# Moving the decay factors of a chunked linear attention to the head of each level, on one Trainium2 core

## The chip, the cores and the metric

The kernel runs on one core of one Trainium2 chip. A core has engines that each work through a queue of their own in the order in which the program gives it, and meet by semaphores: TensorE (PE, matrix products; PEld is its weight load), VectorE (DVE), ScalarE (ACT), GpSimd (POOL) and SyncE (SP), which here only issues transfers. The metric is device time in microseconds (us) for one execution of the whole program.

## The reference, cut to what matters

The program is two transformer-like blocks for 256 rows of width 1024. The first holds a gated linear attention (GLA) with 4 heads of width 128, in chunks of 64 rows; the change touches this part alone. Inside one chunk it computes

```python
b = jnp.cumsum(gc, axis=2)                      # gc: log of the decay, per row and feature
diff = b[:, :, :, None, :] - b[:, :, None, :, :]
decay = jnp.exp(jnp.where(causal, diff, -jnp.inf))
attn = jnp.einsum("bhid,bhijd,bhjd->bhij", qc, decay, kc)
```

The decay depends on i, j and the feature d, so attn is no plain product of q and k. Beside it the same stage makes the projections of the mixer (u @ w_in) and a depthwise causal convolution over 31 rows. After it come output projections, a mixture of 32 experts, and the second block.

## The kernel before, in words

**The levels.** A pair (i, j) with j < i lies in exactly one block of 2m rows whose halves it straddles, for m = 32, 16, 8, 4, 2, 1 (`LEVELS`). With b at the border between the halves, exp(b_i - b_j) splits into a factor for i and one for j. So attn is made in seven levels, `li` = 0 to 6. Levels 0 to 5 each take these steps, and level 6 is the diagonal, with plain q and k:

- `decays(li)`, VectorE: two subtractions of 128x512 (128 partitions, 512 elements each) write the exponents into one of two buffers, `es[li % 2]`. ScalarE, in its own `decays(li)`, takes the exponential in place.
- `factors(li)`, VectorE: two products write q times decay into `qe` and k times decay into `ke`. For level 0 they are 128x1024, for levels 1 to 5 128x512. They wait for the exponential and for TensorE to have read `qe` and `ke` of the level before (`scores[li - 1, 1]`).
- The scores, TensorE: a wait for `decay_v["k", li]`, which the second product of `factors(li)` raises, and then 16 products of 128x128 (L668) into two PSUM banks.
- The masks, VectorE: two operations (L1382 from level 1 on) move the level's part of the two banks into `attn`.

**What is filled in.** Between the levels, each engine has other work written into its queue, by hand and in the same order on all of them. `rows_ada(7 + li)` (VectorE, levels 0 to 2) copies a bank of the conditioning vector, whose sums are 16 products on TensorE (L570), with 4 or 8 small ones behind them (L582). `advance(name, 1)` takes one 256-wide piece of a projection through the split float32 product: a piece is two halves; for each half ScalarE rounds the weights (w_hi, `ACT.Copy` of 128x1024), VectorE subtracts to get the rest (w_lo, a TENSOR_TENSOR of 128x1024 with output `fine`, listed at L1134), and TensorE makes 24 products of 128x256 (L542; L539 for the pieces of v). `LEVEL_PIECES` gives the pieces of each level, (3, 3, 2, 2, 2, 2, 2). `LEVEL_TAPS`, (4, 5, 5, 5, 5, 4, 3), gives the steps of the convolution, each four operations of 128x256 on VectorE (L1142, the first four at L1139).

**The lag.** The queues of the split product are offset. There are NU = 4 buffers for halves. TensorE, in `advance`, makes a half only when more than 3 are split, so at the end of a level three halves stand split and unmade: `flush(NU - 1)`. ScalarE may round a half only when the one four before it has been made.

TensorE's queue in one level, shortened:

```python
for li in range(7):
    if li < 6:
        e.wait_ge(*decay_v["k", li])
    ...                                  # 16 products, scores[li, 0] and scores[li, 1]
    if li < 3:
        ada_sums(7 + li)
    if li < 4:
        ada_to_mod(6 + li)
    for name in fill[done:done + LEVEL_PIECES[li]]:
        advance(name, 1)
```

This part is not touched. VectorE's queue in one level is, in order: `decays(li + 1)`, the masks of `li`, `factors(li + 1)`, `rows_ada`, the pieces of `li`, the taps of `li`. SyncE's loads of the projections wait for the w_lo of three pieces before. The loads of the first expert weights wait for the last output projection (`out_v["w_out", 3]`). GpSimd waits for `scores[2, 1]` before it copies the rows of an attention bias of the second block within memory.

Helpers hide the caller's line: `tt` is L1134, `ts` L1138 or L1139, `stt` L1142, `act` L1845.

Of the kernel before, what the change touches and what calls it, by code (L numbers as in the profile page):

```python
# [137 lines left out]
def build(nc, T, out, scratch):  # L138
    ctx = ExitStack()
    with ctx:  # L140
# [17 lines left out]
        def shaped(v, *shape):  # L158
            names = "abcd"[:len(shape)]
            return v.rearrange(f"p ({' '.join(names)}) -> p {' '.join(names)}", **dict(zip(names, shape)))  # L160

        def flat(v):
            names = "abcd"[:len(v.shape) - 1]
            return v.rearrange(f"p {' '.join(names)} -> p ({' '.join(names)})")
# [11 lines left out]
        def repeat(v, n):  # L176

            return v.rearrange("p (o m) -> p o m", o=1).to_broadcast([P, n, v.shape[1]])
# [289 lines left out]
        def bank_of(done, label):  # L468
            return banks[held.get((done.name, label), 0)]
# [660 lines left out]
        def vector_program(e):  # L1130
            state = dict(split=0, made=0)

            def tt(o, a, b, f):
                return e.tensor_tensor(o, a, b, f)  # L1134
# [6 lines left out]
            def stt(o, a, s, b, f1, f2):  # L1141
                return e.scalar_tensor_tensor(out=o, in0=a, scalar=s, in1=b, op0=f1, op1=f2)  # L1142
# [74 lines left out]
            def advance(name, n):  # L1217

                for _ in range(n):
                    p = pieces[state["split"] // 2]  # L1220
                    assert p.name == name, (p.name, name)
                    for half in range(2):
                        at = state["split"]
                        hi, lo = (x[:, 0:4 * p.width] for x in w_parts[int(p.n >= PIECES1)][at % NU])
                        e.wait_ge(*w_hi_a[p.n, half])
                        tt(lo, flat(p.slot[:, 4 * half:4 * half + 4, :]), hi.bitcast(F32), ALU.subtract).then_inc(
                            *w_lo_v.up((p.n, half)))
                        state["split"] += 1
                        flush(NU - 1)
# [12 lines left out]
            def rows_ada(j):  # L1242

                e.wait_ge(*ada_sum[2 * j + 1])
                if j >= 2:
                    e.wait_ge(*ada_mod[j - 2])
                e.tensor_copy(aacc[:, j % 2, :], bank_of(ada_row_v, j)[:, :]).then_inc(*ada_row_v.up(j))
# [78 lines left out]
            def decays(li):  # L1326

                m = LEVELS[li]
                n = 1024 // (2 * m)
                b3, o = shaped(bf, n, 2 * m), shaped(es[li % 2], n, 2 * m)  # L1330
                if li == 0:
                    e.wait_ge(*cum[3])
                    e.wait_ge(*row_out[0])
                if li > 1:
                    e.wait_ge(*decay_v["k", li - 2])
                border = b3[:, :, m - 1:m].to_broadcast([P, n, m])
                tt(o[:, :, 0:m], border, b3[:, :, 0:m], ALU.subtract).then_inc(*decay_v.up())
                tt(o[:, :, m:2 * m], b3[:, :, m:2 * m], border, ALU.subtract).then_inc(*decay_v.up(("d", li)))

            def factors(li):  # L1340

                m = LEVELS[li]
                n = 1024 // (2 * m)
                et, qt, kt, qo, ko = (shaped(x, n, 2 * m) for x in (es[li % 2], qf, kf, qe, ke))
                late, early = (slice(m, 2 * m), slice(0, m)) if li else (slice(0, 2 * m), slice(0, 2 * m))
                e.wait_ge(*decay_a["e", li])
                if li:
                    e.wait_ge(*scores[li - 1, 1])
                else:
                    e.wait_ge(*out_a["k", 1])  # L1350
                tt(qo[:, :, late], qt[:, :, late], et[:, :, late], ALU.mult).then_inc(*decay_v.up(("q", li)))
                tt(ko[:, :, early], kt[:, :, early], et[:, :, early], ALU.mult).then_inc(*decay_v.up(("k", li)))

            def conv_taps():
                e.wait_ge(*out_v["a", 1])
                e.wait_ge(*fills["zp"])
                for m in range(4):
                    ts(cacc[:, m, :], zp[:, m, 0:256], col("w_dw", m * 31), ALU.mult, col("b_dw", m), ALU.add).then_inc(
                        *conv.up((m, 0)))
                yield  # L1360
                for j in range(1, 31):
                    for m in range(4):
                        e.wait_ge(*conv[m, j - 1])
                        stt(cacc[:, m, :], zp[:, m, j:j + 256], col("w_dw", m * 31 + j), cacc[:, m, :], ALU.mult, ALU.add).then_inc(
                            *conv.up((m, j) if j < 30 or m < 3 else "taps"))
                    yield

            decays(0)
            factors(0)
            taps = conv_taps()  # L1370
            for li in range(7):
                if li < 5:
                    decays(li + 1)
                mk = repeat(masks[:, li, :], 4)
                for tc in range(2):
                    e.wait_ge(*scores[li, tc])
                    ps = shaped(bank_of(masked, ("ps", li, tc))[:, :], 4, P)
                    if li == 0:
                        tt(attn[:, tc, :, :], ps, mk.bitcast(F32), ALU.mult).then_inc(*masked.up(("ps", li, tc)))
                    else:  # L1380
                        e.wait_ge(*masked["ps", li - 1, tc])
                        e.copy_predicated(attn[:, tc, :, :], mk, ps).then_inc(*masked.up(("ps", li, tc)))  # L1382
                if li < 5:
                    factors(li + 1)
                if li < 3:
                    rows_ada(7 + li)
                for name in fill[done:done + LEVEL_PIECES[li]]:
                    advance(name, 1)
                done += LEVEL_PIECES[li]
                if li == STATES_AT:  # L1390
                    b3 = shaped(bf, 16, 64)
                    e.wait_ge(*decay_v["k", 4])
                    tt(shaped(es[0], 16, 64), b3, b3[:, :, 63:64].to_broadcast([P, 16, 64]), ALU.subtract).then_inc(*decay_v.up("dlast"))
                    e.wait_ge(*decay_a["qb"])
                    tt(flat(qb), qf, eb, ALU.mult).then_inc(*decay_v.up("qb"))
                    e.wait_ge(*decay_a["kd"])
                    e.wait_ge(*scores[5, 1])
                    tt(ke, kf, es[0], ALU.mult).then_inc(*decay_v.up("kd"))
                    e.wait_ge(*decay_a["dec"])
                    for c in range(3):  # L1400
                        for g in range(2):
                            e.wait_ge(*states[c, g])
                            if c:
                                e.wait_ge(*states_out[c - 1, g])
                            for j in range(2):
                                hh = 2 * g + j
                                ps = bank_of(states_out, (c, g))[:, j * 256:j * 256 + 256]
                                if c == 0:
                                    ins = e.tensor_copy(St[:, c, hh, :], ps)
                                else:  # L1410
                                    ins = stt(St[:, c, hh, :], St[:, c - 1, hh, :], dec3[:, hh, c:c + 1], ps, ALU.mult, ALU.add)
                            ins.then_inc(*states_out.up((c, g)))
                for _ in range(LEVEL_TAPS[li]):
                    next(taps, None)
# [1001 lines left out]
        for program in (tensor_program, vector_program, scalar_program, gpsimd_program, sync_program):  # L2416
            program(Blank())
# [4 lines left out]
        block.gpsimd(gpsimd_program)  # L2422
        block.scalar(scalar_program)
        block.vector(vector_program)
        block.tensor(tensor_program)

# [61 lines left out]
```

## Time and profile before

| what | value |
|---|---|
| time, median of 3 runs | 1645.45 us (1643.05 to 1647.44) |
| profiled execution, its own time | 1647.44 us |
| its span, first to last instruction | 1645.6 us |
| TensorE busy | 1438.4 us (87%) |
| VectorE busy | 711.6 us (43%) |
| ScalarE busy | 465.1 us (28%) |
| mean granted TensorE clock | 0.932 |

The levels of the GLA lie between about 105 us and 250 us of the span. Instructions of one line that stand together are shown as one row with their count. Times of TensorE's instructions overlap, as one product starts while the one before it drains.

### The profile page before, as it was taken

The page shows a single profiled execution, that of the slowest core. Times are in us where ns is not written, and L with a number is a line of the kernel's source. Part 1 is how long each engine was busy: PE and PEld are TensorE (multiplying, and loading weights), DVE is VectorE, ACT ScalarE, POOL GpSimd, SP SyncE. Part 2 cuts the span into 40 slices and gives each one's busy share as a digit, 9 for nine tenths or more (in the row PEclk, how much of TensorE's full clock was granted, in tenths as well). Part 3 has the DMA queues.
Part 4 walks back from the last instruction along what each step waited for, and adds up shares of the span by engine and source line. Part 5 has one row for each costly group of instructions (what it writes and reads, how often), then busy time and mean ns, then how long its engine had stood idle before and what let it go on. Part 6 is the DMA issues. An engine that isn't in the chain of part 4 may idle for free. (4 is left out here: it accounts for less than half of the span.)

```text
span 1645.6 us, 21865 instructions
## 1 busy us (share of the span) xinstructions
PE 1438.4 (87%) x9454; PEld 1120.0 (68%) x9454; DVE 711.6 (43%) x1172; ACT 465.1 (28%) x653; POOL 1.9 (0%) x15
## 2 busy tenths in 40 slices
PE   6889886995999999999998859999798978799897
PEld 3679885884444444444444349999798878799897
DVE  3447983445101000100010154365637675578854
ACT  1433433322000000000000034344336443445442
POOL 0000000000000000000000000000000000000000
PEclk8999997996999999999999969999999998899999
DMA  9777513849899999999999237443254424255451
GB/s 321 272 245 248 157 64 114 270 165 373 302 366 376 378 390 390 379 377 369 379 389 395 80 95 229 133 133 124 77 166 129 129 92 151 91 178 181 154 189 43
DMA packets 223358, 374.07 MB, mean 227 GB/s; under 512 B 5767, under 2 KB 118809, under 8 KB 223129
## 3 DMA queue, kind: packets, MB, share of 16 engines
q1 hardware_dynamic: 223088, 369.04, 63.6%
q0 software_dynamic: 144, 3.54, 0.7%
q8 instruction: 77, 1.26, 0.3%
q14 instruction: 25, 0.20, 0.0%
q10 hardware_dynamic: 24, 0.03, 0.0%
HBM read 371.51 MB, written 4.62 MB: 229 GB/s over the span
## 5 line engine op out<-in xcount | busy, mean ns | idle before, releaser
L542 PE MATMUL bank<-fine 128*128 128x256 f32 x4656 | 594.0, 291 | 65.2 <-DVE fine L1134 65.1
L542 PEld LDWEIGHTS bank<-fine 128*128 128x128 f32 x4656 | 583.9, 199 | 75.2 <-issue 64.2
L1134 DVE TENSOR_TENSOR fine<-arena,fine 128x1024 fp32r<-128x1024 f32 (+1 forms) x261 | 302.8, 1191 | 204.3 <-ACT fine L1845 195.2
L1845 ACT ACTIVATE fine<-arena 128x1024 fp32r<-128x1024 f32 (+1 forms) x261 | 261.9, 1028 | 191.0 <-PE bank L542 124.5
L1845 ACT ACTIVATE arena<-bank 128x512 f32<-128x512 f32 (+2 forms) x189 | 88.8, 490 | 655.6 <-PE bank L810 185.0
L1134 DVE TENSOR_TENSOR arena<-arena,bank 128x512 f32<-128x512 f32 x16 | 11.0, 689 | 266.3 <-PE bank L810 266.2
L1845 ACT ACTIVATE arena<-arena 128x1024 f32<-128x1024 f32 (+6 forms) x93 | 65.1, 726 | 194.7 <-DVE arena L1134 98.4
L810 PE MATMUL bank<-arena 128*64 128x512 f32 x544 | 120.1, 594 | 0.0
L810 PE MATMUL bank<-above,arena 128*64 128x512 f32 x480 | 105.7, 594 | 0.0
L1142 DVE SCALAR_TENSOR_TENSOR arena<-arena 128x256 f32<-128x256 f32 (+2 forms) x261 | 105.4, 472 | 0.3
L1134 DVE TENSOR_TENSOR arena<-arena 128x512 f32<-128x512 f32 (+5 forms) x154 | 99.1, 666 | 9.4 <-ACT arena L1845 6.7
L810 PEld LDWEIGHTS bank<-arena 128*64 128x64 f32 x544 | 38.0, 136 | 75.9 <-issue 75.9
L835 PE MATMUL bank<-arena 128*64 128x512 f32 x320 | 79.7, 651 | 8.9 <-ACT arena L1845 8.9
L1134 DVE TENSOR_TENSOR arena<-bank,arena 128x256 f32<-128x256 f32 (+6 forms) x92 | 36.3, 434 | 101.7 <-PE bank L542 31.6
L1565 DVE COPY arena<-bank 128x512 f32<-128x512 f32 x16 | 11.1, 692 | 159.4 <-PE bank L835 159.4
L810 PEld LDWEIGHTS bank<-above,arena 128*64 128x64 f32 x480 | 33.7, 137 | 66.8 <-issue 66.7
L792 PEld LDWEIGHTS bank<-arena 128*128 128x128 f32 x512 | 61.0, 199 | 17.1 <-issue 17.1
L1114 PE MATMUL bank<-fine 128*128 128x256 f32 x528 | 65.8, 289 | 5.7 <-DVE fine L1134 5.7
L849 PE MATMUL bank<-arena 128*128 128x256 f32 x256 | 59.1, 383 | 12.6 <-ACT arena L1845 12.6
L1114 PEld LDWEIGHTS bank<-fine 128*128 128x128 f32 x528 | 65.6, 198 | 5.8 <-issue 5.8
L849 PEld LDWEIGHTS bank<-arena 128*128 128x128 f32 x256 | 47.0, 189 | 32.3 <-issue 26.2
L792 PE MATMUL bank<-arena 128*128 128x128 f32 x512 | 64.0, 285 | 5.7 <-issue 5.7
(157 smaller groups left out, 907.5 us busy)
## 6 DMA issues: line engine op xcount, KB each, us to landing
arena<-in_w SPq DMA_DIRECT2D x108, 1024.0 KB, 10.2
above<-in_w SPq DMA_DIRECT2D x84, 1024.0 KB, 9.8
arena<-in_w_in SPq DMA_DIRECT2D x62, 1024.0 KB, 5.5
arena<-in_w_ada SPq DMA_DIRECT2D x24, 1024.0 KB, 8.0
arena<-in_ffn_w_up SPq DMA_DIRECT2D x22, 1024.0 KB, 5.1
arena<-in_ffn_w_down SPq DMA_DIRECT2D x11, 1024.0 KB, 4.8
arena<-in_w_ada_f SPq DMA_DIRECT2D x8, 1024.0 KB, 8.9
arena<-in_w_gla_o SPq DMA_DIRECT2D x4, 1024.0 KB, 8.4
```

Of the source, the lines that this page charges most:

```text
L542: ins = e.matmul(o, w[:, k, j * P:j * P + P], x[:, kt, :], start=start, stop=stop, skip_group_check=True)
L792: ins = e.matmul(bank[:, j * P:j * P + P], uT[:, tc, k * P:k * P + P], hot2[:, tc, pair * P:pair * P + P], start=tc == 0, stop=tc == 1)
L810: ins = e.matmul(bank[64 * x:64 * x + 64, :], xg[:, i, 4 * th + k, 64 * x:64 * x + 64], slot[:, x, k, :], start=th == 0 and k == 0, stop=t ...
L835: ins = e.matmul(ob[c][64 * x:64 * x + 64, :], hidT[:, i, 2 * th + k, 64 * x:64 * x + 64], slot[:, x, k, 512 * c:512 * c + 512], start=th ...
L849: ins = e.matmul(banks[4 + m // 2][:, (m % 2) * 256:(m % 2) * 256 + 256], ye[:, i, m * P:m * P + P], sendT[:, i, :], start=pair == 0 and m ...
L1114: ins = e.matmul(o, w[:, 0, m * P:m * P + P], x[:, at, :], start=n == 0 and c == 0 and m % 2 == 0, stop=n == 21 and c == 2, skip_group_che ...
L1134: return e.tensor_tensor(o, a, b, f)
L1142: return e.scalar_tensor_tensor(out=o, in0=a, scalar=s, in1=b, op0=f1, op1=f2)
L1565: e.tensor_copy(ye[:, i, 512:1024], banks[3][:, :]).then_inc(*expert_v.up(("ye", pair)))
L1845: return e.activation(o, i, f, bias=bias, scale=scale)
```

## The change

`factors` leaves its two places and gets a new one at the head of each level. The first call, `factors(0)`, still follows `decays(0)` directly. The calls for levels 1 to 5, ten instructions, move from behind the masks of the level before to behind its taps. No instruction is added or removed, and the other engines' queues stay as they were.

```diff
             decays(0)
-            factors(0)
             taps = conv_taps()
             for li in range(7):
+                if li < 6:
+                    factors(li)
                 if li < 5:
                     decays(li + 1)
                 mk = repeat(masks[:, li, :], 4)
@@
-                if li < 5:
-                    factors(li + 1)
                 if li < 3:
                     rows_ada(7 + li)
                 for name in fill[done:done + LEVEL_PIECES[li]]:
                     advance(name, 1)
```

## Rows read from the trace of the kernel before

**Rows 1.** The page: TensorE's and VectorE's 40 slices of 41 us, and the clock.

```profile
PE   6889886995999999999998859999798978799897
DVE  3447983445101000100010154365637675578854
PEclk8999997996999999999999969999999998899999
```

**Rows 2.** Waits from 105 to 206 us: who for whom, total us, times, longest.

```profile
ACT arena L1845 <- DVE arena L1134: 47.6, 6, 10.9
...
PE bank L542 <- DVE fine L1134: 4.5, 2, 2.7
```

**Rows 3.** Timeline of TensorE, levels 1 to 5: start, us, what, count [idle before].

```profile
133.38 1.95 PE L668 MATMUL bank<-arena 128*128 128x128 f32 x16
...
138.02 14.63 PE L542 MATMUL bank<-fine 128*128 128x256 f32 x120
...
155.37 1.95 PE L668 MATMUL bank<-arena 128*128 128x128 f32 x16
...
160.01 12.11 PE L539 MATMUL bank<-fine 128*128 128x256 f32 x96
171.95 1.95 PE L668 MATMUL bank<-arena 128*128 128x128 f32 x16
...
174.55 8.87 PE L539 MATMUL bank<-fine 128*128 128x256 f32 x72
185.14 3.10 PE L542 MATMUL bank<-fine 128*128 128x256 f32 x24 [1.72 <-DVE fine L1134]
188.08 1.95 PE L668 MATMUL bank<-arena 128*128 128x128 f32 x16
189.78 8.87 PE L542 MATMUL bank<-fine 128*128 128x256 f32 x72
201.39 4.61 PE L542 MATMUL bank<-fine 128*128 128x256 f32 x24 [2.73 <-DVE fine L1134]
205.83 1.95 PE L668 MATMUL bank<-arena 128*128 128x128 f32 x16
...
222.85 1.97 PE L684 MATMUL bank<-arena 128*128 128x128 f32 x8 [3.57 <-DVE arena L1134]
```

**Rows 4.** Timeline of VectorE, levels 0 to 3.

```profile
132.34 1.23 DVE L1134 TENSOR_TENSOR fine<-arena,fine 128x1024 fp32r<-128x1024 f32 x1 [2.14 <-ACT fine L1845]
...
139.53 1.28 DVE L1134 TENSOR_TENSOR arena<-arena 128x512 f32<-128x512 f32 x2
...
142.00 1.28 DVE L1134 TENSOR_TENSOR arena<-arena 128x512 f32<-128x512 f32 x2
...
154.33 1.23 DVE L1134 TENSOR_TENSOR fine<-arena,fine 128x1024 fp32r<-128x1024 f32 x1 [2.14 <-ACT fine L1845]
155.47 8.00 DVE L1142 SCALAR_TENSOR_TENSOR arena<-arena 128x256 f32<-128x256 f32 x20
163.39 1.28 DVE L1134 TENSOR_TENSOR arena<-arena 128x512 f32<-128x512 f32 x2
...
182.58 1.28 DVE L1134 TENSOR_TENSOR arena<-arena 128x512 f32<-128x512 f32 x2
```

**Rows 5.** Timeline of TensorE: a restart after a long idle.

```profile
1191.37 30.83 PE L542 MATMUL bank<-fine 128*128 128x256 f32 x240 [9.22 <-DVE fine L1134]
```

**Rows 6.** TensorE in 8 us from a restart: us, busy (count), granted clock, DMA.

```profile
1191.37:1199.37 8.00, 8.00 (x52) 0.74 0.77 241
1355.88:1363.88 8.00, 8.00 (x54) 0.79 0.78 259
...
1424.82:1432.82 8.00, 8.00 (x44) 0.61 0.21 69
```

**Rows 7.** Timeline of GpSimd, and of SyncE's transfers for the first experts.

```profile
157.87 0.62 POOL L2247 DMA_DIRECT2D scratch<-scratch  x1 [156.70 <-PE bank L668]
...
367.80 9.62 SPq L2360 DMA_DIRECT2D above<-in_w  x6
```

## The prediction, on record before the change was run

> **What bounds the kernel now.** I read the page's slices first. The levels lie in slices 3 to 6, where TensorE is busy nine tenths of the time and VectorE six to nine tenths, and the clock is full in most of them [rows 1]. So here TensorE is close to never idle, and any idle time that it gets is new time. Next the waits of this stretch: TensorE waits for VectorE only twice, 4.5 us together, while ScalarE waits for VectorE for 47.6 us [rows 2]. ScalarE's waits cost nothing yet: it sits at an exponential that VectorE's taps hold back, while TensorE lives on the three halves that stand split.
>
> Then the timelines of both engines, side by side. TensorE starts the scores of levels 1 to 5 at 133.38, 155.37, 171.95, 188.08 and 205.83, right behind the last half of the fill, mostly with no idle time before them [rows 3]. VectorE runs the taps of level 0 until 139.53 and those of level 1 from 155.47 to 163.39 [rows 4]. The reader should see that each time TensorE starts the scores of a level while VectorE is still at, or only beginning, the taps of the level before. That is possible because `factors` of the next level was done before the fill: the pair for level 2 stands at 142.00, 13 us before its scores [rows 3, 4].
>
> **The change part by part.** Nothing is added. For level 0 the order is the same as before: `decays(0)`, `factors(0)`, `decays(1)`. The ten instructions for levels 1 to 5 cost 1.28 us a pair wherever they stand [rows 4]. They move past VectorE's three `rows_ada`, past the 24 w_lo of the fill (12 pieces) with two move-outs of the pieces of a, and past 96 tap operations. No transfer is issued by them. `decays(li + 1)` now stands behind `factors(li)`, but the pair was ahead of it in the queue before too, so its exponential is not delayed by the move alone.
>
> What is late next is TensorE's wait for `decay_v["k", li]`. Behind it in TensorE's queue stand the scores, the conditioning sums, and the three halves already split. These need nothing from VectorE, yet cannot pass. ScalarE then waits for these halves, to get a buffer for its next one, and the w_lo, the taps and the next `factors` wait behind that. So each level becomes a ring: scores, fill, last w_lo, taps, factors, scores.
>
> That TensorE's products don't pass one another shows in the trace. The factors of level 4 were ready at 183.86 (182.58 + 1.28), but its scores ran only at 188.08, behind a half that itself waited 1.72 us for its w_lo [rows 3, 4].
>
> *Level 0.* Its last w_lo (132.34) waits for ScalarE, which waits for TensorE, so 1.28 us less work ahead of it does not bring it forward [rows 4]. The taps end at 139.53; factors 1.28; with 0.1 for the signal (my allowance) the scores of level 1 start at 140.91, not 133.38: **+7.53**.
>
> *The tail of a ring.* The fifth half of level 1 ends at 138.02 + 14.63 = 152.65, 2.93 us a half. The last w_lo starts at 154.33: 1.68 us for ScalarE's move-out and w_hi. The taps start 1.14 later and take 7.92 to 163.39, then factors 1.28 and 0.1 [rows 3, 4]. Tail: 12.12 us behind the last half but one. Since the last half takes 2.93 of them, TensorE is idle 9.2 us a level.
>
> *The rings.* Scores to fill takes 4.64 in levels 1 and 2 (138.02 - 133.38, 160.01 - 155.37), 2.60 in level 3, 1.70 in level 4. Then come the halves but the last: five in level 1 (14.63), three in the others (8.79). The earlier w_lo of a level are in time: the fourth half is wanted 8.8 us into the fill, while the masks and the exponential take a few us.
>
> - Level 1: 4.64 + 14.63 + 12.12 = 31.39, before 21.99: **+9.40**
> - Level 2: 4.64 + 8.79 + 12.12 = 25.55, before 16.58: **+8.97**
> - Level 3: 2.60 + 8.79 + 12.12 = 23.51, before 16.13: **+7.38**
> - Level 4: 1.70 + 8.79 + 12.12 = 22.61, before 17.75: **+4.86**
>
> All "before" figures are differences of the starts in [rows 3]. In levels 3 and 4 the old waits of 1.72 and 2.73 us, and 1.5 us of a half made slowly (4.61 against 3.10), go away; that is in the smaller terms. Level 5 moves nothing: from its scores to the turning of k takes 17.02 us (205.83 to 222.85) on TensorE's pace, before and after. Sum at full clock: 7.53 + 9.40 + 8.97 + 7.38 + 4.86 = **38.1 us**.
>
> *The clock.* TensorE will restart five times after 7.5 to 9.2 us of idleness. The nearest row is the restart at 1191.37 after 9.22 us idle: granted clock 0.74 over the next 8 us, all of them busy [rows 5, 6]. A clock of half (1.2 for 2.4 GHz) for part of these 8 us loses (1 - 0.74) x 8 = 2.1 us of work. Of nine restarts that I looked at in this way the lowest loss is 1.7 (0.79) and the highest 3.1 (0.61). I take the nearest row: 5 x 2.1 = **10.4 us**, bounds 8.4 and 15.6. All of it is on the path, since scores and fill are at the head of the ring.
>
> The Trainium skill, page "TensorE: Matmul & The Clock Gate", section "HAM oscillation — how this bites in real kernels", puts about 1.67 us at the lower clock, half of it lost, on each restart of its thin matmul kernel. An estimate by that page would be 5 x 0.83 = 4.2 us in place of 10.4, and 1690 us for the whole. The restarts of this trace all lose about twice that or more [rows 6].
>
> *Behind the levels.* The next stages follow by waits, not by the clock on the wall. The first expert loads are issued at 367.80, behind the last output projection [rows 7], so the transfers of the experts move by the full delay and give none back. GpSimd's copy waits for level 2's scores (157.87) and moves too; its result is wanted only in the second block, behind all the experts, and only a delay as long as that stage would bring it onto the path. The total is 38.1 + 10.4 = 48.5 us. On the profiled execution's own 1647.44 us that is 1695.9; it lies 2.0 above the median of 1645.45, from which it would be 1694.0. I say **1695**.
>
> **The rivals.**
>
> *A. The prepared halves cover the wait (not slower).* If TensorE took the three split halves while the factors are awaited, 3 x 2.93 = 8.8 us of work would stand against 9.2 us of idleness: 0.4 in each of levels 1 to 4, 1.6 in all, while the old waits and the slow half, 1.72 + 2.73 + 1.5, vanish. That gives 1647.4 - 4.3 = 1643. It decides if the halves can be made ahead of the scores. The wait stands before them in the queue, and the row at 188.08 shows a ready product held back by one before it [rows 3]. 2 in 100.
>
> *B. The idle time comes, the clock costs little.* Restart at 185.14 after 1.72 us idle cost nothing (3.10 for 24 products) [rows 3]. If the five were like that: 1647.4 + 38.1 = 1685.5. Against it: idle times here are five times longer. 5 in 100. The page's figure named above lies on this side.
>
> *C. A part is given back later.* Something that waited after the levels for another cause, such as a transfer in flight, now finds it done. One wait like the 3.57 us before the turning of k, or two [rows 3], would give 1695.9 - 7.1 = 1689 at most. I see no wait there that is not for VectorE, ScalarE or TensorE itself, which all move together. 6 in 100.
>
> *D. The rings are longer.* With TensorE restarted, the masks, exponential, w_hi and w_lo of the new level queue behind one another, and each of levels 1 to 4 has a wait like 1.72 or 2.73 in the fill besides: + 4 x 2.2 = 8.9, 1705. It decides when the fourth half waits for its w_lo more than 8.8 us behind the start of the fill. 6 in 100.
>
> **How the numbers follow.** My forecast has 81 in 100, B 5, C 6, D 6, A 2. Its own range is the clock's bounds (1693.9 to 1701.1 on the profiled time, 2 less on the median) and 2 us for runs that differ: 1690 to 1702. Reaching a little toward B and C below and D above: 1687 to 1703. A change of 0.3% is 5 us and about what can be told from none. Every case but A is beyond it on the slow side; A straddles the bound. So faster 1, same 1, slower 98 in 100.
>
> **What would show each step.** In the profile of the changed kernel: scores of level 1 about 7.5 us later, preceded by 7.5 us idle; four more idle times of about 9 us before L668, their releaser VectorE's L1134; none before the L542 and L539 of levels 3 and 4; intervals between scores of about 33, 28, 26 and 25 us with the slow restarts in them; a granted clock near 0.5 in the first 4 us of each; the turning of k about 17 us (19 with the slow start) behind the scores of level 5; the first expert loads near 416. I am wrong if the idle times are shorter than the taps, if the fill itself waits, or if the delay at the first expert loads is not the delay of the end.

## The result: 3.2% slower, by idle time on TensorE

The changed kernel takes 1696.78 us (median of 4 runs, 1693.73 to 1702.46); the kernel before, in the same comparison, 1644.25 us (4 runs). The ratio is 1.0321, 95% interval 1.0288 to 1.0353, so about 53 us more, between 47 and 58 by the interval. The profiled execution took 1693.61 us, its span 1691.8 us. The forecast was 1695, range 1687 to 1703.

The page's TensorE and clock slices of the changed kernel show where: slices of 42 us, and the dip is in the fourth to sixth. TensorE's digits there are 6, 7 and 5, where they were 9, 8 and 8 before [rows 1].

```profile
PE   5986758699599999899989958999979987799997
DVE  3446566344501000100100034445457686578854
PEclk7998778899599999999999989989989998899999
```

The waits from 105 to 254 us (engine, line, whom it waited for: total us, times, longest) answer to [rows 2]. TensorE no longer waits for a w_lo at all. It waits six times for the factors. The first of the six, 3.8 us for level 0, was there before; the other five are new.

```profile
ACT arena L1844 <- DVE arena L1134: 51.9, 6, 11.6
...
PE bank L668 <- DVE arena L1134: 47.8, 6, 9.2
```

The timeline of TensorE from the scores of level 0 to the turning of k (start, us, what, count, idle before) answers to [rows 3].

```profile
108.06 3.48 PE L668 MATMUL bank<-arena 128*128 128x128 f32 x16 [3.77 <-DVE arena L1134]
...
114.39 17.52 PE L542 MATMUL bank<-fine 128*128 128x256 f32 x144
139.23 3.62 PE L668 MATMUL bank<-arena 128*128 128x128 f32 x16 [7.33 <-DVE arena L1134]
...
145.55 14.64 PE L542 MATMUL bank<-fine 128*128 128x256 f32 x120
...
172.26 3.78 PE L668 MATMUL bank<-arena 128*128 128x128 f32 x16 [9.20 <-DVE arena L1134]
...
179.07 11.75 PE L539 MATMUL bank<-fine 128*128 128x256 f32 x96
199.96 3.78 PE L668 MATMUL bank<-arena 128*128 128x128 f32 x16 [9.14 <-DVE arena L1134]
...
225.46 3.78 PE L668 MATMUL bank<-arena 128*128 128x128 f32 x16 [9.14 <-DVE arena L1134]
228.89 12.82 PE L542 MATMUL bank<-fine 128*128 128x256 f32 x96
250.91 3.78 PE L668 MATMUL bank<-arena 128*128 128x128 f32 x16 [9.20 <-DVE arena L1134]
254.34 12.14 PE L542 MATMUL bank<-fine 128*128 128x256 f32 x96
270.05 1.97 PE L684 MATMUL bank<-arena 128*128 128x128 f32 x8 [3.56 <-DVE arena L1134]
271.94 7.53 PE L695 MATMUL bank<-arena 64*128 64x256 f32 x24
```

Two things are to be seen. Five idle times stand ahead of L668, and the three prepared halves sit behind it, inside the x120 and x96 that follow. And the scores take 3.6 to 3.8 us where they took 1.95.

VectorE over part of the same stretch (the end of level 1 and the first wait in the fill of level 2) shows the tail of the ring: last w_lo, taps, then factors and exponents as one row of four.

```profile
161.86 1.23 DVE L1134 TENSOR_TENSOR fine<-arena,fine 128x1024 fp32r<-128x1024 f32 x1 [2.15 <-ACT fine L1844]
163.01 8.00 DVE L1142 SCALAR_TENSOR_TENSOR arena<-arena 128x256 f32<-128x256 f32 x20
170.93 2.48 DVE L1134 TENSOR_TENSOR arena<-arena 128x512 f32<-128x512 f32 x4
...
183.80 1.23 DVE L1134 TENSOR_TENSOR fine<-arena,fine 128x1024 fp32r<-128x1024 f32 x1 [3.67 <-ACT fine L1844]
```

The granted clock in the 8 us from each of the five restarts (us, busy with count, clock, share of the DMA engines) answers to [rows 6].

```profile
139.23:147.23 8.00, 8.00 (x54) 0.79 0.26 83
172.26:180.26 8.00, 8.00 (x50) 0.72 0.30 111
199.96:207.96 8.00, 8.00 (x52) 0.75 0.01 3
225.46:233.46 8.00, 8.00 (x45) 0.64 0.01 2
250.91:258.91 8.00, 8.00 (x51) 0.73 0.00 0
```

SyncE's transfers for the first experts are issued later by 49.6 us than in [rows 7]:

```profile
417.40 10.01 SPq L2359 DMA_DIRECT2D above<-in_w  x6
```

### The profile page after: what moved, and what is told of

It is laid out like the page before. It is cut to its first block and busy times, and to the rows that moved or that the text cites. A ratio compares the mean times of both kernels' runs of the same rounds, so it can differ in the third digit from the quotient of the medians.

```text
span 1691.8 us, 21865 instructions
## 1 busy us (share of the span) xinstructions
PE 1445.4 (85%) x9454; PEld 1127.6 (67%) x9454; DVE 713.6 (42%) x1172; ACT 466.3 (28%) x653; POOL 1.9 (0%) x15
```

## The experiments

All times are medians; each ratio is to runs of the kernel before on the same chip, whose medians were 1643.18 to 1647.02 us.

### The changed kernel again

> The changed kernel once more, unaltered, beside the others. My theory (the prepared halves stand behind TensorE's wait, and the clock falls in each idle time) gives 48.5 us above the kernel before, about 1694. The first comparison lay between 47 and 58 us above; the levels of its profile account for 48.8 us. If something outside the levels adds to it, this run should again lie over 50 us above the kernel before.

Measured: 1696.02 us, ratio 1.0318 (1.0304 to 1.0332), 50 to 55 us more. Its profile repeats the other to 0.1 us in every level: idle times of 7.33, 9.20, 9.14, 9.14 and 9.20 us, and scores of level 5 to turning of k 19.13 us. So the loss is steady, and a little more than the 48.5 us of the sum.

### Is the clock a cost of its own? Two runs with TensorE kept busy

```diff
+                    for _ in range((0, 56, 70, 70, 70, 70)[li]):
+                        e.matmul(banks[7][:, 384:512], ident, ident, start=True, stop=True)
                     e.wait_ge(*decay_v["k", li])
```

> The changed kernel, with products that nobody reads put on TensorE ahead of its wait for the factors of levels 1 to 5: 56 in level 1, 70 in each other, 128x128, some 0.12 us each (6.8 and 8.5 us of the idle 7.3 and 9.2 us). They change no result and add nothing to the path if TensorE would be idle there. Theory: the clock stays full through the restarts, the scores take 1.95 us again and not 3.6 to 3.8, and the time falls by about 10 us against the changed kernel, to about 1685. Rival (the restarts cost nothing on the path, since the fill is paced by the other engines): within 3 us of the changed kernel. Second rival (the products are late themselves and lengthen the wait): slower than the changed kernel.

Measured: 1715.86 us, ratio 1.0431 (1.0413 to 1.0448), 19.8 us above the changed kernel. The second rival held in this form, by a mistake in the number. TensorE's timeline in levels 1 and 2:

```profile
137.57 12.67 PE L662 MATMUL bank<-arena 128*128 128x128 f32 x112
150.07 1.95 PE L670 MATMUL bank<-arena 128*128 128x128 f32 x16
...
172.08 15.79 PE L662 MATMUL bank<-arena 128*128 128x128 f32 x140
187.71 1.95 PE L670 MATMUL bank<-arena 128*128 128x128 f32 x16
```

56 products show as 112 entries: a float32 product of this form is two entries. (So the "16 products" of the scores, as they are called ahead of the prediction, are 8 products in 16 entries, and the conditioning sums likewise; no duration hangs on it.) The filling took 12.50 and 4 x 15.63 us up to the scores, in place of idle 7.33, 9.20, 9.14, 9.14 and 9.20: 31.0 us too long, or 30.2 when the 0.17 us by which each filling overlaps the product before it are taken off. The scores took 1.95 us again, and the granted clock in the 8 us from each start of the scores was 1.00. 30.2 less 19.8 leaves 10.4 us that full clock gave back. With the number put right:

```diff
+                    for _ in range((0, 28, 36, 36, 36, 36)[li]):
```

> The run kept_busy again with its number put right. There every 128x128 float32 product showed as two entries, 0.113 us each, so that 56 and 70 products took 12.7 and 15.8 us in place of the 6.8 and 8.5 us meant, longer than the idle time by 31.7 us in all. Now 28 products ahead of level 1 (6.3 us of 7.3 idle) and 36 ahead of each of levels 2 to 5 (8.1 us of 9.2); they change no result. Theory (the clock's fall in the idle time costs about 2 us a restart, all on the path): 9 to 13 us less than the changed kernel, 1683 to 1687, and 1.95 us for each level's scores. Rival (the restarts cost nothing on the path): within 3 us of 1696.

Measured: 1686.45 us, ratio 1.0249 (1.0227 to 1.0271). That is 42.0 us above its own kernel before, where the changed kernel is 52.8 above: 10.8 us less, and the two intervals don't meet. The scores take 2.05 us, and the granted clock over the 8 us from them is 1.00 in all five levels (2.4 GHz), where the changed kernel has 0.50 (1.2 GHz) in the first 4 us of four restarts and 0.58 in those of the fifth. In the two profiles the stretch from the scores of level 0 to the turning of k differs by 9.9 us (152.07 against 161.99). The five windows above lose (1 - clock) x 8 = 1.7, 2.2, 2.0, 2.9 and 2.2 us, 11.0 in all. All these readings lie between 9.9 and 11.0 us, and the clock is a cost of its own on the path. The trace of this run for level 2:

```profile
166.25 8.20 PE L662 MATMUL bank<-arena 128*128 128x128 f32 x72
175.62 2.05 PE L670 MATMUL bank<-arena 128*128 128x128 f32 x16 [1.16 <-DVE arena L1136]
```

### Is it the place behind the fill, or behind the taps?

Of the calls at the head of the levels only that of `factors(0)` stays; the others go behind the fill, ahead of the taps (the new place alone is shown).

```diff
                 done += LEVEL_PIECES[li]
+                if li < 5:
+                    factors(li + 1)
                 if li == STATES_AT:
```

> Factors of level li + 1 placed behind the fill of level li, as in the changed kernel, but ahead of its taps (7.92 us). Theory: the taps are what TensorE waits for, the fill alone costs little, since the last w_lo starts 1.68 us behind the last half but one. The ring's tail is then 1.68 + 1.14 + 1.28 + 0.1 = 4.2 us, idle 1.3 to 1.5 us a level with no fall of the clock; 3 to 6 us above the kernel before, about 1649. Rival (the place behind the fill is what costs, as all w_lo must be done first): more than half of the loss stays, 1670 or more.

Measured: 1652.34 us, ratio 1.0049 (1.0036 to 1.0063), 6 to 10 us more, against 53. So nearly all of the loss is the taps between the last w_lo and the factors. TensorE idles 1.28, 1.28, 1.22, 1.81 and 1.94 us ahead of the scores, where the tail said 1.3 to 1.5, and in levels 3 and 4 it also waits 0.94 and 1.85 us for a w_lo. The scores of level 3:

```profile
175.06 2.05 PE L668 MATMUL bank<-arena 128*128 128x128 f32 x16 [1.22 <-DVE arena L1134]
```

From the scores of level 0 to the turning of k it takes 120.34 us against 113.15 before (109.70 to 222.85): 7.2 more, where I had expected 3 to 6. Part of the miss is level 5, which takes 1.6 us more than before: its clock fell (scores 2.59 us in place of 1.95, fill 12.84 us for 96 entries in place of 11.75). That short idle times bring no fall of the clock was thus wrong once in five.

### Are the prepared halves held up by the order?

```diff
+                    if li:
+                        flush()
                     e.wait_ge(*decay_v["k", li])
```

> The changed kernel's VectorE order; TensorE makes the three split halves before it waits for the factors of levels 1 to 5 rather than behind the scores. Theory (rival A of the prediction made true): 8.8 us of ready work covers most of the idle 7.3 to 9.2 us, but each level then starts with nothing prepared and waits 1 to 2 us for its first w_lo; some 6 us above the kernel before, 1645 to 1656, and no idle time over 5 us ahead of the scores. Rival (the factors come so late that what stands in front of the wait does not matter, the ring is closed by VectorE's own work): over 1680.

Measured: 1654.78 us, ratio 1.0065 (1.0052 to 1.0079), 9 to 13 us more. VectorE's late order stays, and 41 us of 53 go, with TensorE's queue alone changed. Its timeline for levels 2 and 3:

```profile
167.87 2.05 PE L670 MATMUL bank<-arena 128*128 128x128 f32 x16 [0.56 <-DVE arena L1136]
...
173.81 11.75 PE L539 MATMUL bank<-fine 128*128 128x256 f32 x96 [1.05 <-DVE fine L1136]
186.25 2.05 PE L670 MATMUL bank<-arena 128*128 128x128 f32 x16 [0.68 <-DVE arena L1136]
```

The idle 9 us are now 0.6 there and 1.05 ahead of the fill. The cause is shown: ready work stood behind a wait that it did not need. Expected were about 6 us; the profile has 7.6 up to the turning of k (111.36 to 232.10), the waits for a first w_lo reaching 2.5 us in level 4. Here too the clock fell once, in the fill of level 3 (13.10 us for 96 entries).

### One late level alone

The kernel before, with only `factors(1)` at the head of level 1.

> The kernel before with one pair of factors moved, that of level 1, behind the fill and taps of level 0. Theory: one idle time of 7.4 us and one slow restart, 1.7 to 2.1 us, so 9 to 10 us above the kernel before, some 1653; the intervals between the scores of levels 2 to 5 as before. Rival (the queues have slack that takes up one late level, and only the repetition costs): under 4 us above.

Measured: 1654.20 us, ratio 1.0054 (1.0035 to 1.0074), 6 to 12 us more. The profile has one idle time of 7.33 us and scores of 3.56 us; levels 0 and 1 take 7.7 and 1.6 us more than before. The intervals of levels 2 and 3 are those of before (16.59 and 16.12 us). That of level 4 is 16.23 against 17.75: its wait of 2.73 us for a w_lo is still there, but the half behind it is made at full clock, in 3.10 us where it took 4.61.

```profile
211.08 3.10 PE L542 MATMUL bank<-fine 128*128 128x256 f32 x24 [2.73 <-DVE fine L1134]
```

So one late level costs its idle time and its restart, and no slack in the queues takes them up.

### The taps moved into the gaps of the fill, factors late

```diff
+        BETWEEN = {(0, 2): (1, 1), (1, 0): (0, 2), (1, 1): (0, 1), (1, 2): (0, 1)}
+        BETWEEN |= {(li, i): (0, (2, 1)[i]) for li in (2, 3, 4) for i in (0, 1)}
+        TAPS_AFTER = (2, 1, 2, 2, 2, 4, 3)
```

`BETWEEN` gives, by level and piece, how many tap steps stand ahead of the w_lo of each of its two halves; `TAPS_AFTER`, in place of `LEVEL_TAPS`, gives those behind the fill. The lines by which `advance` takes these steps are left out here.

> The changed kernel with part of each level's taps moved up, into the places in the fill where VectorE waits for ScalarE (2 steps of 4 in level 0, 4 of 5 in level 1, 3 of 5 in levels 2 to 4, 1.6 us a step). The factors stay at the head of the level. Theory (a level is a ring, and what VectorE does between its last w_lo and the factors is paid in full): 3.2 + 6.4 + 3 x 4.8 = 24 us less, and one or two of the slow restarts gone, in all 20 to 30 us less than the changed kernel, 1666 to 1676. Rival (the w_lo behind a tap step come late and TensorE waits for them instead): less than 12 us won, with new idle times of L542 in the fill.

Measured: 1672.16 us, ratio 1.0167 (1.0145 to 1.0189). It is 27.7 us above its own kernel before, so 25 less than the changed kernel. The idle times are 4.45, 2.87, 4.39, 4.39 and 4.45 us: 4.75 less behind the fills of levels 2 to 4, three steps' worth, and no new one stands in the fill. All five together are 23.5 us shorter; the clock still fell in four of the five. The price is what lies in the tail.

```profile
185.23 3.78 PE L670 MATMUL bank<-arena 128*128 128x128 f32 x16 [4.39 <-DVE arena L1136]
```

### The same insight in the kernel before

Factors stay early here. TensorE's waits for a w_lo, 1.72 and 2.73 us [rows 3], should be open to the same means.

```diff
-        LEVEL_TAPS = (4, 5, 5, 5, 5, 4, 3)
+        BETWEEN = {(0, 2): (0, 1), (1, 1): (1,), (1, 2): (0, 1)}
+        TAPS_AFTER = (3, 4, 5, 5, 4, 3, 2)
```

From here on `BETWEEN` lists the halves (0 or 1) that get one step ahead of their w_lo.

> The kernel before, factors where they were, with 5 of the 31 tap steps moved up into VectorE's idle places in the fill of levels 0 and 1, and one step less behind the fill in levels 0, 1, 4, 5 and 6. Theory: VectorE reaches levels 2 to 4 some 3 to 5 us earlier, so that TensorE's waits of 1.72 and 2.73 us in levels 3 and 4 and the slow restart of 1.5 us shrink or go; 2 to 6 us below the kernel before, about 1639. Rival (the steps delay the w_lo, or the time is lost again at the next wait for VectorE): within 2 us.

Measured: 1644.47 us, ratio 1.0003 (0.9989 to 1.0016). The rival held. The waits are 1.51 and 2.71 us, hardly changed: the last w_lo of level 2 waits for ScalarE and so for TensorE, which takes VectorE's lead away.

```profile
168.97 1.23 DVE L1135 TENSOR_TENSOR fine<-arena,fine 128x1024 fp32r<-128x1024 f32 x1 [0.94 <-ACT fine L1848]
```

The next run keeps the five steps in the fill, and has `TAPS_AFTER = (4, 5, 4, 3, 4, 3, 3)`.

> As taps_between (the kernel before, 5 tap steps moved into the fill of levels 0 and 1), but the steps that this frees are taken away behind the fill of levels 2 to 4, one, two and one, and levels 0, 1, 5 and 6 keep 4, 5, 3 and 3. Theory from the profile of taps_between: each level's last w_lo is paced by TensorE, so VectorE's lead from level 1 is lost in level 2, and only the work between the last w_lo of a level and the first of the next counts. One step (1.6 us) less in level 2 takes away the wait of 1.51 us in level 3, two steps less in level 3 the wait of 2.71 us in level 4 with its slow restart of 1.4: 4 to 6 us below the kernel before. Rival (waits for VectorE reappear later, at the turning of k or at the layer norm): within 2 us, as taps_between.

Measured: 1641.58 us, ratio 0.9977 (0.9963 to 0.999), 2 to 6 us less. Both waits are gone, for one of 0.30 us in level 2. From the scores of level 0 to the turning of k: 107.57 us against 113.15, so 5.6 less. The stretch behind the turning of k takes 2.7 of them back (29.33 against 26.67 us; more on it below).

The next has one step behind the fill of level 5 in place of three, and two behind `kd`:

```diff
                     tt(ke, kf, es[0], ALU.mult).then_inc(*decay_v.up("kd"))
+                    for _ in range(2):
+                        next(taps, None)
```

> As taps_fewer, and two tap steps of level 5 put behind the factor of k that TensorE turns, where VectorE waits 4.1 us for the states. Theory: the taps end 3.2 us earlier, and TensorE's wait of 5.1 us for them ahead of the layer norm's mean shrinks by as much; 7 to 9 us below the kernel before. Rival (the steps delay the copies of the states, for which TensorE's banks wait, or the clock after a shorter idle time falls all the same): no better than taps_fewer.

Measured: 1641.80 us, ratio 0.9976 (0.9965 to 0.9987): no better. The steps did run in the gap, but the wait for the taps stayed at 4.92 us, since level 6 again has its last w_lo from TensorE's pace and three steps behind it. The last run moves these three:

```diff
+        BETWEEN |= {(6, 0): (1,), (6, 1): (0, 1)}
+        TAPS_AFTER = (4, 5, 4, 3, 4, 1, 0)
```

> As taps_fewer_gap, with the three tap steps of level 6 moved up into its fill, to the places where VectorE waited 2.7, 1.2 and 2.1 us for ScalarE. In that profile the last w_lo of level 6 (239.46) is paced by TensorE, and the three steps behind it (4.8 us) are what TensorE then waits 4.92 us for. Theory (the work between the last w_lo and the next thing that TensorE waits for is paid in full): this wait shrinks by 4 us or more, and the slow restart behind it (3.5 us for 8 entries) goes too; 7 to 10 us below the kernel before, 1635 to 1638. Rival (the time comes back at the later waits, 6.2 us ahead of the turning of the outputs): as taps_fewer, some 4 us below.

Measured: 1635.82 us, ratio 0.9941 (0.992 to 0.9962), 6 to 13 us less, and faster than both kernels. In taps_fewer_gap the mean of the layer norm (L702, x8) stood so:

```profile
245.59 3.50 PE L702 MATMUL bank<-arena 128*128 128x256 f32 x8 [4.92 <-DVE arena L1143]
```

and in no_tail_taps, with no idle time and at full clock:

```profile
240.16 1.89 PE L703 MATMUL bank<-arena 128*128 128x256 f32 x8
```

## Why the prediction was right, and where it was short

*Level 0.* Said +7.53, measured 31.17 against 23.68 us between the scores of levels 0 and 1: +7.49. The last w_lo kept its place relative to TensorE.

*The rings.* Idle 9.2 us a level was said; it is 9.20, 9.14, 9.14 and 9.20. The intervals to the next scores are 33.03, 27.70, 25.50 and 25.45 us against 21.99, 16.58, 16.13 and 17.75: +11.04, +11.12, +9.37 and +7.70, clock included. The old waits in levels 3 and 4 went, as the sum had it.

*The clock.* Said 10.4, read 11.0 in five windows, 10.4 by kept_busy, and 10.8 by the medians of kept_busy_short or 9.9 by its profile. The row nearest in idle time was a good guide, while the five restarts differ by up to 1.2 us. In the first 4 us of the five restarts the clock was 0.58, 0.50, 0.50, 0.50 and 0.50, near the 0.5 that was said. The estimate worked out from the Trainium skill, page "TensorE: Matmul & The Clock Gate", section "HAM oscillation — how this bites in real kernels", 4.2 us, is too low for this kernel.

*Level 5.* Said 17.02 plus a slow start, about 19; measured 19.14. The sum up to the turning of k was 48.5, and the profile has 161.99 against 113.15 us from the scores of level 0: 48.8.

*Behind the levels* the prediction was short. Its sum let everything behind the turning of k take the same time. From there to the mean of the layer norm it takes 29.29 us (270.05 to 299.34) against 26.67 before: +2.6. The states (L695) take 7.53 us against 6.21, and the scores of level 6 behind them 3.52 against 2.05. The clock was lower there, over the 10 us from the turning: in the changed kernel

```profile
270.05:280.05 10.00, 10.00 (x35) 0.50 0.00 0
```

and in the kernel before

```profile
222.85:232.85 10.00, 9.99 (x49) 0.67 0.00 0
```

48.8 + 2.6 is 51.4 us, against 52.5 and 52.8 in the two comparisons. This term is not tied to the change as such: of the kernels with early factors, taps_fewer also needs 29.33 us for this stretch; of those with late ones, ahead_of_taps and halves_first need 26.63. Nor do slow restarts in the levels decide it: both kernels without them differ, kept_busy with 26.63 and kept_busy_short with 29.29. What decides it in a given kernel stays open. The rest, about 1 us, is within the intervals.

The profiled spans differ by 46.2 us only. The prediction named a sign of being wrong: a delay at the first expert loads that is not the delay of the end. By the profiles the sign is there, 49.6 us at the loads and 46.3 at the projection behind the experts' stage (L1000, 1222.4 and 1268.7). The two profiles account for it. The scores of level 0 start 1.6 us earlier in the changed kernel's, so that from there to the loads it is 51.2. From the loads to L1000 it takes 851.3 us against 854.6, 3.3 less. But these 3.3 us don't go with the order of the factors: taps_fewer, with early factors, also takes 851.3 us, and kept_busy_short, with late ones, 854.6. So no part of the loss is shown to be given back there, and the medians show none.

*Where the number was lucky.* 1695 lies 1.8 us from the measured median, closer than the sum deserves. The sum was put on a base of 1647.44, the slowest of the four runs of the kernel before, and 1645.45; their median is 1644.25. On 1644.25 the 48.5 us give 1692.8. The base was some 2 us too high and the sum 4 us too small, and the two errors partly cancelled.

*Two readings that were off.* In slices 3 to 6 TensorE's digits are 8, 9, 8 and 8 and VectorE's 4, 7, 9 and 8, not nine tenths and six to nine [rows 1]. And from 105 to 206 us TensorE waits for VectorE three times, not two: the 3.8 us ahead of the scores of level 0 are missing from [rows 2]. Neither enters the sum.

*The rivals.* A (the halves cover the wait) is false for the change and true once TensorE's queue is changed, at 1655 and not at 1643, since the next level then starts with nothing prepared. B (the clock costs little) is refuted by kept_busy_short. C: nothing was given back that the medians show. D: the changed kernel has no wait in the fill.

## What to carry to other kernels

Where an engine's queue has a wait ahead of work that is ready, the wait costs all that the other engine does before it signals, however much work is prepared. Look for the last item that the waiting engine itself paces, here the last w_lo of a level, and count what stands between it and the next signal: that tail is paid in full, and work moved out of it into the gaps before it cost nothing here. A lead gained further ahead than that item is lost at it. And price each long idle time with its restart, here some 2 us for each of the five of 7.3 to 9.2 us.

## What was not expected of the hardware

After idle times of 1.7 to 2.8 us the clock fell in some cases and not in others, and their length does not sort them. In ahead_of_taps it fell after 1.94 us ahead of the scores of level 5, once TensorE was already at work again (0.96 in the first 1.4 us, 0.50 in the next 1.1; scores 2.59 us, fill 12.84); a wait of 1.85 us had ended 5 us before. After 1.81 us ahead of level 4, with 0.94 us some 5 us before, it did not (scores 2.05 us). In halves_first it fell after 1.75 us ahead of the fill of level 3 (0.61 over 4 us) and not after 2.54 us in level 4 (1.00). The wait of 2.73 us in level 4 was followed by a clock of 0.63 in the kernel before and of 1.00 in one_level. What sorts these cases was not tried.

And the restart at the turning of k is a long one. In the changed kernel the clock stayed at 0.50 for 12 us (270.0 to 282.0), with TensorE busy all the time by the trace, and in the kernel before it was 0.50 for 4 us and 0.66 over the next 4. Both wait 3.6 us there. The restarts into scores and fill lost only 1.7 to 2.9 us of work each.
